# Narrowing the weight-remainder product from 256 to 144 streamed columns in a split-precision transformer block

**Profile.** The page is one execution under the profiler, slowest core; times in us unless marked ns, Lnnn a source line. Parts: engine busy times, 40 slices in busy tenths (PEclk is TensorE's granted clock), DMA queues, the critical chain, the costliest instruction groups (busy, mean ns, idle before and its releaser), DMA issues.

```text
span 500.0 us, 7535 instructions; the slowest of 8 cores (493.1 to 500.0 us)
## 1 busy us (share of the span) xinstructions
PE 489.0 (98%) x3201; PEld 439.1 (88%) x3201; DVE 277.8 (56%) x394; ACT 232.3 (46%) x345; POOL 52.7 (11%) x50
## 2 busy tenths in 40 slices
PE   6999999999999999999999999999999999999995
PEld 3777888977777788878899999999999999999994
DVE  3720077845211586855221979777766752657682
ACT  5645413444341756444331676566545742551361
POOL 0023310000120203244000000000000000005200
PEclk9988899889999999999998888888899989888888
DMA  7969204740002633344669778778888888777861
GB/s 240 325 203 325 95 21 139 230 117 0 1 1 71 182 126 128 120 135 137 200 199 260 230 221 234 233 238 234 236 263 259 262 231 270 218 206 219 244 207 42
DMA packets 25536, 91.26 MB, mean 183 GB/s; under 512 B 3016, under 2 KB 3032, under 8 KB 25376
## 3 DMA queue, kind: packets, MB, share of 16 engines
q1 hardware_dynamic: 23472, 83.40, 55.3%
q0 software_dynamic: 1888, 7.35, 5.1%
q10 hardware_dynamic: 144, 0.04, 0.0%
HBM read 90.26 MB, written 0.52 MB: 182 GB/s over the span
## 4 chain that ended last, share of the span: by engine, by line
PE 88%; issue 5%; DVE 3%; ACT 2%; DMA 1%; POOL 0%; SPq 0%; POOLq 0%; DVEq 0%
PE PS L463 18%; PE PS L464 16%; PE PS L474 15%; PE PS L440 7%; PE PS L442 6%; PE PS L441 6%; PE PS L467 2%; PE PS L705 2%; PE PS L466 2%; PE PS L717 2%; PE PS L697 2%; DMA RAW<-in_w 1%; PE PS L639 1%; PE PS L688 1%; DVE WIN L1332 1%
## 5 line engine op out<-in xcount | busy, mean ns | idle before, releaser
L1025 DVE TENSOR_TENSOR LOW<-RAW,HIGH 128x1024 fp32r<-128x1024 f32 (+1 forms) x108 | 132.7, 1246 | 41.9 <-ACT HIGH L772 41.5
L772 ACT ACTIVATE HIGH<-RAW 128x1024 fp32r<-128x1024 f32 (+1 forms) x108 | 110.9, 1039 | 69.0 <-DMA RAW<-in_w 68.2
L463 PE MATMUL PS<-ACT_A,HIGH 128*128 128x288 f32 x392 | 108.5, 315 | 0.0
L464 PE MATMUL PS<-ACT_A,LOW 128*128 128x256 f32 x392 | 106.5, 294 | 0.0
L463 PEld LDWEIGHTS PS<-ACT_A,HIGH 128*128 128x128 f32 x392 | 80.9, 206 | 1.2 <-issue 1.1
L464 PEld LDWEIGHTS PS<-ACT_A,LOW 128*128 128x128 f32 x392 | 81.5, 208 | 0.0
L463 PE MATMUL PS<-HID,HIGH 128*128 128x288 f32 x248 | 64.4, 302 | 0.0
L464 PE MATMUL PS<-HID,LOW 128*128 128x256 f32 x248 | 64.4, 287 | 0.0
L464 PEld LDWEIGHTS PS<-HID,LOW 128*128 128x128 f32 x248 | 48.8, 197 | 0.0
L463 PEld LDWEIGHTS PS<-HID,HIGH 128*128 128x128 f32 x248 | 48.7, 196 | 0.0
L1183 DVE TENSOR_REDUCE SM<-PS 128x1 f32<-128x384 f32 (+1 forms) x18 | 16.0, 889 | 45.1 <-PE PS L621 30.9
(11 more groups left out here) (244 smaller groups left out, 761.5 us busy)
## 6 DMA issues: line engine op xcount, KB each, us to landing
RAW<-in_w SPq DMA_DIRECT2D x148, 512.0 KB, 4.8
XTOK<-in_xtok POOLq DMA_DIRECT2D x8, 512.0 KB, 8.2
XRAW<-in_xt SPq DMA_DIRECT2D x7, 512.0 KB, 10.6
RAW<-in_misc SPq DMA_DIRECT2D x4, 264.0 KB, 9.7
CONSTR_RAW<-in_constr POOLq DMA_DIRECT2D x1, 1028.0 KB, 10.3
H<-in_xt POOLq DMA_DIRECT2D x1, 576.0 KB, 9.4
XRAW<-in_xt SPq DMA_DIRECT2D x2, 256.0 KB, 5.8
GAIN_OUT<-in_gain_out POOLq DMA_DIRECT2D x1, 512.0 KB, 8.6
```

The lines of the kernel that those rows point to most:

```text
L463: pe.matmul(both, high, mv, start=first, stop=False)
L464: ins = pe.matmul(low_o, low, mv[:, 0:2 * OWN], start=False, stop=False)
L772: return act.activation(dst, src, ACT.Copy, **more)
L1025: return dve.tensor_tensor(dst, src, hi.bitcast(F32), ALU.subtract)
```

**Starting point.**

| | before |
|---|---|
| time, median of 3 runs | 503.62 us (502.69 to 530.32) |
| profiled execution, span of the slowest core | 500.0 us (cores: 493.1 to 500.0) |
| PE busy | 489.0 us, 98% |
| PE weight load (PEld) busy | 439.1 us, 88% |
| VectorE (DVE) busy | 277.8 us, 56% |
| ScalarE (ACT) busy | 232.3 us, 46% |
| GpSimd (POOL) busy | 52.7 us, 11% |
| DMA | 91.26 MB, mean 183 GB/s |
| mean granted TensorE clock: slowest core; dies 0 and 1 | 0.906; 0.907 and 0.913 |

**Computes.**

```python
def first_block(x, p, ...):
    u = rms_norm(h, g_mix[i])
    z = u @ w_in[i]                        # q, k, v of two attentions, gates
    ...
    h = h + mixed @ w_mix_out[i]
    u = rms_norm(h, g_mlp[i])
    h = h + jnp.square(jax.nn.relu(u @ w_ff1[i])) @ w_ff2[i]      # 1024 -> 4096 -> 1024
    ple_gate = jax.nn.sigmoid(rms_norm(h, g_ple[i]) @ w_ple_gate[i])
    h = h + ple_gate * (p[i] @ w_ple_proj[i])
    return rms_norm(h, g_final)

def second_block(...):                     # DEPTH = 1: the pool mixer alone
    h = h + pool_mixer(rms_norm_2(h, norm_w[i]), ...)
    return rms_norm_2(h, final_norm_w)
```

**Modification.** The LOW matmul takes the first 144 columns of the moving tile instead of the first 256, and writes the first 144 of the bank. Both orders of the pair (the usual one, and that of the last step) are changed alike.

```diff
-                            both, low_o = PS[:, b0 + b, 0:2 * T], PS[:, b0 + b, 0:2 * OWN]
+                            both, low_o = PS[:, b0 + b, 0:2 * T], PS[:, b0 + b, 0:T]
...
                                 pe.matmul(both, high, mv, start=first, stop=False)
-                                ins = pe.matmul(low_o, low, mv[:, 0:2 * OWN], start=False, stop=False)
+                                ins = pe.matmul(low_o, low, mv[:, 0:T], start=False, stop=False)
                             else:
-                                pe.matmul(low_o, low, mv[:, 0:2 * OWN], start=False, stop=False)
+                                pe.matmul(low_o, low, mv[:, 0:T], start=False, stop=False)
                                 ins = pe.matmul(both, high, mv, start=False, stop=True)
```

**Outcome.** The kernel now needs 3.3% less time.

| | before | after |
|---|---|---|
| time, median of 4 runs each | 503.15 us | 486.01 us |
| ratio, with 95% interval | | 0.9665 [0.9615, 0.9715] |
| profiled execution, span of the slowest core | 500.0 us | 482.6 us |
| mean granted clock, dies 0 and 1 | 0.907 and 0.913 | 0.943 and 0.945 |

The account below looks back on a forecast made before the run. The prediction took TensorE as the bound: 704 remainder products going from 118 to about 256 ns add 97 us at full clock, 107 at 0.906, taken as 102. It forecast 606 us, between 578 and 632.

Parts of the forecast that it names:

- TensorE bounds the kernel and every remainder product is on the path: From 100 us on TensorE is busy without gaps; none of the 704 remainder (LOW) products can be hidden.
- A remainder product costs 118 ns at the full clock: Down-stage pair: starts 0.25 us apart, 227 ns of columns plus about 11 ns per product; remainder product 118 ns.
- The step that failed: Narrowed remainder products: fp32r at 144 columns likelier streams at the plain f32 rate, each going from 118 to about 256 ns.
- The chance of 0.81 on slower: Whole kernel: probability 0.81 that the change makes it slower by over 2%.
- The f32 price inside that step: Plain f32 products of 144 columns: 17 records in 2.69 us, 316 ns a product at clock 0.81, 256 at full.
- the 97: All 704 remainder products: 97 us added at the full clock by going from 118 to about 256 ns.
- The other side: Remainder products at 144 columns lose 47 ns each, 36 us at the granted clock, 8 us become weight waits; 476 us.
- the one-pass rate: Remainder products: fp32r streamed at one column a cycle, so price goes by columns; no row showed it at 144.
- Weights come no later: Weight supply: DMA load, at 0.87 of capacity in the down stage, only eases, so nothing there gives time back.
- The clock was taken to stay near 0.906: TensorE's granted clock: the run's 0.906 was used to turn 97 us at the full clock into 107 us.
- the 107: All 704 remainder products: 107 us added at clock 0.906, taken as 102 us in case the clock is granted higher.
- The 11 ns on top of each product: Each product of a pair: about 11 ns beyond its columns at one a cycle, read at the full clock.

**Why the prediction was wrong.**

The main cause of the measured 17 us, 503.15 to 486.01, is the clock granted to TensorE, not the shorter stream. Over the up stage the kernel before stood at 0.81 for all of its 72 us; in the profile with the change the clock rose to 1.00 13 to 17 us into the stage, and the mean over the execution is 0.944 against 0.906 on the slowest core. On a chip that kept both kernels at 0.98 to 1.00, the change was worth 4.8 us, ratio 0.9906 [0.9882, 0.9930].

- **TensorE bounds the kernel and every remainder product is on the path.** Right. It is 97% busy after, and with the remainder widened to 288 columns the 14 ns more of each of 704 products, 9.9 us, came out as 8.8 us.
- **A remainder product costs 118 ns at the full clock.** Right: pairs of 251 ns, of which 132 are the high product, leave 119.
- **The step that failed: an fp32r product of 144 columns was taken to be streamed at four cycles a column, as the plain f32 products of that width are, so that 118 ns become 256.** It was an extrapolation from another operand type; the sole support was that no fp32r row was narrower than 256. Measured, the pair fell from 251 to 243 ns, and with the load behind it halved the narrow product took 68 ns, 60 ns of stream at one column a cycle and 8 on top. There is no such penalty at 144 columns. The timelines say the same without that run: from the start of a remainder product to the start of the high product behind it are about 26, 64, 94 and 118 ns with 32, 144, 200 and 256 columns. The chance of 0.81 on slower rested on this step alone.
- **The f32 price inside that step was off too: 316 ns a product at a clock of 0.81, 256 at the full one.** The length of the row it was read from holds the tail of its last record. By their starts, 128 records of that shape took 122 ns each at the full clock (254.31 to 269.89 us in the narrowed kernel on another chip), 243 ns a product of two records. That would take 9 us off the 97, and changes nothing of the outcome.
- **The other side was priced wrongly too: 47 ns a product if the one-pass rate holds.** It was 7 to 8. At the full clock a product's slot is the larger of two times: its own stream with 8 to 12 ns on top, and the load of the weights of the product behind it, about 111 ns for 128 columns. With 256 columns the stream was 118 ns and hid that load almost exactly; with 144 it would be 68 to 71 ns, and the load is bare. This was shown by halving one load at a time. With 64 weight columns for the remainder tile (loaded during the high product, under its 132 ns) the pair stayed at 243 ns. With 64 for the high tile (loaded during the remainder product) it fell to 200 ns, and that kernel took 464.5 us where the kernel before took 486.2. In the timelines the wait appears behind the start of the high product, 180 ns to the next start in place of 132; the slots count it with the remainder product, beside which the load runs. The Trainium skill, TensorE: Matmul & The Clock Gate, LDWEIGHTS (loading the stationary operand), puts a load at its columns divided by 1.2, in ns, 107 for 128 columns, whatever the rows. The traces are near that: slots of 112 ns when both products stream 144 columns. The Trainium skill, TensorE: Matmul & The Clock Gate, Step-by-step, says that the next tile's weights load while this one's matmul runs; the two halved runs agree, with 243 and 200 ns.
- **"Weights come no later" and DMA at 0.87 of its capacity.** DMA rose from 0.80 to 0.87 in the up stage and from 0.85 to 0.89 in the down stage, and in these two TensorE waited 0.6 us in all for a remainder tile. Right, for a smaller gain than the one it was written for.
- **The clock was taken to stay near 0.906: 97 us were divided by it, and 5 us of the 107 taken off in case it rose.** This is where most of the measured difference was. At 0.81 a pair takes 280 ns with 256 and with 144 columns alike: 288 columns at one a cycle take 148 ns at that clock, and 132 ns are left, the stream of 256 columns in the one kernel and, as an estimate from the same subtraction, the bare load in the other. The 11 ns on top of each product, which the forecast added at any clock, are not there at 0.81: 544 columns alone are 280 ns. So a pair costs 29 to 37 ns more at 0.81 than at 1.00, and the up stage with its 256 pairs took 64.8 us in place of 72.4 once the clock was granted again. The Trainium skill, TensorE: Matmul & The Clock Gate, Seeing it yourself, tells of a peak-current limiter that takes a die with three or more cores in dense matmuls to 13/16 of the clock. The up stage of the kernel before agrees, at 0.81; the same stage at a mean of 0.96 with the change, and the same kernel at a mean of 0.98 to 1.00 on other chips, do not, so the limit is no constant of an all-core kernel.

That the change itself raised the granted clock is not shown. That it did would rest on the times, 501.4 to 503.6 us in three of four runs of the kernel before and 485.0 to 487.2 in all four with the change, and on one profile of each. Why the grant would rise with fewer streamed columns was not isolated: on the chips of the experiments the kernel before was not limited, so there was nothing to win back. And 3.3 us of the difference in span lie ahead of the first changed product, at a clock of 0.91 and 0.98 against 0.89 and 0.91 in the two first 50 us. The two profiles thus differed in clock before any changed instruction of that execution had run, and a difference between the runs that has nothing to do with the change remains possible for up to 12 of the 17 us.

**What to carry to other kernels.**

At the full clock, price a matmul in a chain of different weights as the larger of its stream and the load of the next weights. Here, with 128 weight columns, going from 256 streamed columns down to 144 or 32 saved 6 to 8 ns of 119, since the load was left; what helps there is fewer or narrower weight loads. Read the granted clock of the stretch before pricing in ns, in the run at hand and in runs on other chips: 503 and 483 us are the same kernel. Do not take the rate of one operand type for another because no row shows the case; a doubt of that kind belongs in the range.

**What the runs showed of the hardware that was not expected.**

- An fp32r product keeps one column a cycle at 144 columns (a slot of 68 ns where no longer load hid it). Behind a load of 128 weight columns the slot of the remainder product was 132, 119, 113, 111 and 112 ns for 288, 256, 200, 144 and 32 columns at the full clock, each the pair less the 132 ns of the high product.
- After a short wait TensorE can lose half of its clock and not get it back although it is busy. With 32 columns in the remainder product seven of eight cores fell to 0.50, the 1.2 GHz level, during a wait of 1.3 to 1.8 us or within 2 us of its end, and then PE stayed busy without gaps for over 200 us at 0.50; pairs went from 244 to about 453 ns and the kernel from 485.4 to 582.4 us. The core whose wait at that place was 0.9 us stayed at the full clock and took 470.5 us. With 144 columns in both products cores fell to 0.50 in the same way, at waits of 0.7 to 2.2 us, and the kernel took 508.2 us and 532.0 us, in spite of 224 ns a pair where the clock was full. With 144 columns beside a high product of 288 no core of the eight runs had a mean clock under 0.935; in its profile on the chip where it took 478.4 us seven cores showed no such fall at this place, and the one that did, after a wait of 1.7 us, was back at the full clock about 3 us later. So in these profiles the falls begin at a wait, and they lasted longer where less was streamed afterwards; the two were not taken apart.
- The same kernel took 503.2 us at a mean clock of 0.907 beside the change, and 485.4, 483.2 and 486.2 us at about 0.99 on the three chips of the experiments.
